# RWKV-7 block solve: gathers, order of the fronts and the tile of blocks

## What was changed

Five things change together. The tile UL becomes two tiles, used by turns. `blocks_z` is laid out with the directions inside the heads, so that four gathers of 64x4x16 return a solution instead of eight of 64x2x16. The fronts of pair m+2 stand at parts 0, 1, 3 and 4 of a level instead of 0 to 7. `send_front` and `send_solution` are split into a store and a gather. The gather of the first front's blocks follows its store at part 1; the gathers of the solution and of the second front's blocks are issued at part 5, and the weights' and inputs' fetches at part 6 instead of part 3.

```diff
--- before.py
+++ after.py
@@ -1526,7 +1526,7 @@
         self.lora = [self.small[:, i * TB:(i + 1) * TB] for i in range(3)]
-        self.UL = a.sb("UL", [2 * SOLVED, BLOCK, BLOCK])
+        self.UL = [a.sb(f"UL{i}", [2 * SOLVED, BLOCK, BLOCK]) for i in range(2)]
         self.Zb, self.prod = (a.sb(m, [SOLVED, BLOCK, BLOCK]) for m in ("Zb", "prod"))
         self.Zc = [a.sb(f"Zc{i}", [P, 4, BLOCK]) for i in range(2)]
@@ -1612,7 +1612,8 @@
     abk = lambda r: slots[r % SL][:, 0:(16 if own(r) else 8) * P].rearrange("p (m d n) -> p m d n", m=2, d=2)
     ab = lambda r, d, i: abk(r)[:, 0, d, head(i)]
     ak = lambda r, d, i: abk(r)[:, 1, d, head(i)]
-    U_s, L_s = first.UL[0:SOLVED, :, :], first.UL[SOLVED:2 * SOLVED, :, :]
+    U_of = lambda m: first.UL[m % 2][0:SOLVED, :, :]
+    L_of = lambda m: first.UL[m % 2][SOLVED:2 * SOLVED, :, :]
     Zb_s, prod_s, Zc_s = first.Zb, first.prod, first.Zc
     Zt_s = prod_s
     FR = [banks[:, i * 4 * P:(i + 1) * 4 * P] for i in D2]
@@ -1645,8 +1646,9 @@
     cleared = sem("cleared")
     pool_turn, pe_turn, act_turn = (Steps(sem(f"{e}_turn"), same(n)) for e, n in (
         ("pool", ["Z"]), ("pe", ["bk", "X"]), ("act", ["bk", "X"])))
-    a_out, blocks_in, z_out, z_in = (sem(n) for n in ("a_out", "blocks_in", "z_out", "z_in"))
-    GATHERS = 8 * 16
+    a_out, z_out, z_in = (sem(n) for n in ("a_out", "z_out", "z_in"))
+    blocks_in = [sem(f"blocks_in{i}") for i in range(2)]
+    GATHERS = 4 * 16
     z_outs = lambda m: 16 * sum(2 if own_pair(i) else 1 for i in range(m))
     END = LEVELS - 1
     pairs = lambda names: [names] * NM
@@ -1674,7 +1676,7 @@
     PARTS = [(n, part) for n in range(LEVELS) for part in (("T", "X", "Z") if n < END else ("T", "end"))]
     SCANS = [[(0, 0)], [(0, 1)], [(0, 2), (0, 3)], [(0, 4), (0, 5)], [(1, 0)], [(1, 1)], [(1, 2), (1, 3)], [(1, 4), (1, 5)]]
-    FRONTS = [[(0, 0)], [(0, 1)], [(0, 2)], [(0, 3)], [(0, 4), (1, 0)], [(1, 1), (1, 2)], [(1, 3)], [(1, 4)]]
+    FRONTS = [[(0, 0), (0, 1)], [(0, 2), (0, 3), (0, 4)], [], [(1, 0), (1, 1)], [(1, 2), (1, 3), (1, 4)], [], [], []]
     def walk(front, solve, turn, level, scan, prepare, prepared, end=lambda place: None):
@@ -1716,49 +1718,50 @@
     def place(m, d, rr, h):
-        at = ((2 * d + rr) * 2 + h) * NBLK
+        at = (((2 * d + rr) * 2 + h) if own_pair(m) else ((2 * rr + h) * 2 + d)) * NBLK
         return slice(at, at + NBLK)
-    def send_front(sp, r, n):
-        if n == FRONT - 1:
-            m, rr = r // 2, r % 2
-            sp.wait_ge(dve_front.sem, dve_front.value(r, last_of(r, 1)))
-            sp.dma_start(blocks_a[r, 0:P * 4 * P].rearrange("(j d x) -> j d x", d=2, x=2 * P),
-                         abk(r)[:, 0, :, 0:2 * P]).then_inc(a_out, 16)
-            if m:
-                sp.wait_ge(pool_solve.sem, pool_solve.whole(m))
-            sp.wait_ge(a_out, 16 * (r + 1))
-            by_block = blocks_a[r].rearrange("(b x) -> b x", b=NBLK)[:, 0:BLOCK * 4 * P]\
-                .rearrange("b (j h i) -> b j h i", h=4, i=P)
-            for d in D2:
-                tile = L_s if own(r) and d else U_s
-                for h in range(2):
-                    sp.dma_start(tile[place(m, d, rr, h), :, :], by_block[:, :, 2 * d + h, 0:BLOCK])\
-                        .then_inc(blocks_in, 16)
-    def send_solution(sp, m, part):
-        if part == len(STEPS) - 1:
-            sp.wait_ge(pool_solve.sem, pool_solve.whole(m + 1))
-            if own_pair(m):
-                for d, tile in enumerate((Zb_s, Zt_s)):
-                    q = slice(d * SOLVED // 2, (d + 1) * SOLVED // 2)
-                    sp.dma_start(blocks_z[m, d].rearrange("r h b n -> (r h b) n"),
-                                 tile[q, :, :].rearrange("p j i -> p (j i)")).then_inc(z_out, 16)
-            else:
-                sp.dma_start(blocks_z[m].rearrange("d r h b n -> (d r h b) n"),
-                             Zb_s[:, :, :].rearrange("p j i -> p (j i)")).then_inc(z_out, 16)
-            if m:
-                sp.wait_ge(pool_turn.sem, pool_turn.whole(2 * m))
-            sp.wait_ge(z_out, z_outs(m + 1))
-            for rr in range(2):
-                for d in D2:
-                    for h in range(2):
-                        src = blocks_z[m, d, rr, h].rearrange("(q b) (j i) -> (b j) q i", q=2, i=BLOCK)
-                        sp.dma_start(Zc_s[rr][half(h), 2 * d:2 * d + 2, :], src).then_inc(z_in, 16)
+    def send_front(sp, r):
+        sp.wait_ge(dve_front.sem, dve_front.value(r, last_of(r, 1)))
+        sp.dma_start(blocks_a[r, 0:P * 4 * P].rearrange("(j d x) -> j d x", d=2, x=2 * P),
+                     abk(r)[:, 0, :, 0:2 * P]).then_inc(a_out, 16)
+    def gather_blocks(sp, r):
+        m, rr = r // 2, r % 2
+        if m >= 2:
+            sp.wait_ge(pool_solve.sem, pool_solve.whole(m - 1))
+        sp.wait_ge(a_out, 16 * (r + 1))
+        by_block = blocks_a[r].rearrange("(b x) -> b x", b=NBLK)[:, 0:BLOCK * 4 * P]\
+            .rearrange("b (j h i) -> b j h i", h=4, i=P)
+        for d in D2:
+            tile = L_of(m) if own(r) and d else U_of(m)
+            for h in range(2):
+                sp.dma_start(tile[place(m, d, rr, h), :, :], by_block[:, :, 2 * d + h, 0:BLOCK])\
+                    .then_inc(blocks_in[m % 2], 16)
+    def send_solution(sp, m):
+        sp.wait_ge(pool_solve.sem, pool_solve.whole(m + 1))
+        if own_pair(m):
+            for d, tile in enumerate((Zb_s, Zt_s)):
+                q = slice(d * SOLVED // 2, (d + 1) * SOLVED // 2)
+                sp.dma_start(blocks_z[m, :, :, d].rearrange("r h b n -> (r h) b n"),
+                             tile[q, :, :].rearrange("p j i -> p (j i)")).then_inc(z_out, 16)
+        else:
+            sp.dma_start(blocks_z[m].rearrange("r h d b n -> (r h d b) n"),
+                         Zb_s[:, :, :].rearrange("p j i -> p (j i)")).then_inc(z_out, 16)
+    def gather_solution(sp, m):
+        if m:
+            sp.wait_ge(pool_turn.sem, pool_turn.whole(2 * m))
+        sp.wait_ge(z_out, z_outs(m + 1))
+        for rr in range(2):
+            for h in range(2):
+                src = blocks_z[m, rr, h].rearrange("d (q b) (j i) -> (b j) (d q) i", q=2, i=BLOCK)
+                sp.dma_start(Zc_s[rr][half(h), :, :], src).then_inc(z_in, 16)
     def mask_front(dve, r, n):
         tile = abk(r)
@@ -1790,14 +1793,14 @@
         done = lambda ins, name: pool_solve.done(ins, m, name)
         mine = lambda name: pool.wait_ge(pool_solve.sem, pool_solve.value(m, name))
-        U, right = U_s, slice(SOLVED // 2, SOLVED)
+        U, L, right = U_of(m), L_of(m), slice(SOLVED // 2, SOLVED)
         if part == 0:
-            pool.wait_ge(blocks_in, 2 * 4 * 16 * (m + 1))
+            pool.wait_ge(blocks_in[m % 2], 2 * 4 * 16 * (m // 2 + 1))
             if pool_turn.next:
                 pool.wait_ge(pool_turn.sem, pool_turn.next)
             between(pool)
             if own_pair(m):
-                done(pool.tensor_copy(U[right, :, :], L_s[right, :, :].rearrange("p j i -> p i j")), "upper")
+                done(pool.tensor_copy(U[right, :, :], L[right, :, :].rearrange("p j i -> p i j")), "upper")
                 mine("upper")
             if m:
                 pool.wait_ge(z_out, z_outs(m))
@@ -1858,8 +1861,15 @@
         for q in map(half, R2):
             sp.dma_start(same_s[q, :], at["same_block"][q, q]).then_inc(masks_in, 16)
-    begin = Begin(load_masks,
-                  lambda sp, what, r, n: send_front(sp, r, n) if what == "front" else send_solution(sp, r, n) if r == 0 else None,
+    def begin_sync(sp, what, r, n):
+        if what == "front" and n == FRONT - 1:
+            send_front(sp, r)
+            gather_blocks(sp, r)
+        if what == "solve" and r == 0 and n == len(STEPS) - 1:
+            send_solution(sp, 0)
+            gather_solution(sp, 0)
+    begin = Begin(load_masks, begin_sync,
                   lambda pool, what, r, n: None if what == "front" else solve_blocks(pool, r, n),
                   lambda dve, what, r, n: mask_front(dve, r, n) if what == "front" else None,
                   lambda pe, what, r, n: front_products(pe, r, n) if what == "front" else None)
@@ -1917,20 +1927,31 @@
                             sp.dma_start(level_s[q, d, :, :], at["levels"][d, 0:END, q, q].rearrange("l p n -> p l n"))\
                                 .then_inc(tables_in, 16)
-                    def scan(r, n):
-                        if r == FETCH_AT and n == 4:
+                    prep.sync_start(sp)
+                    def front(r, n):
+                        if n == FRONT - 1:
+                            send_front(sp, r)
+                            if r % 2 == 0:
+                                gather_blocks(sp, r)
+                    def level(m, n, part):
+                        if (n, part) == PARTS[5] and m + 1 < NM:
+                            gather_solution(sp, m + 1)
+                            if 2 * m + AHEAD + 1 < NR:
+                                gather_blocks(sp, 2 * m + AHEAD + 1)
```

(10 more changed lines are left out.)

## The program it belongs to

```python
def rwkv7_scan(r, decay, k, v, a_vec, b_vec, reverse):
    def step(S, inp):
        r_t, w_t, k_t, v_t, a_t, b_t = inp
        sa = jnp.einsum('bhvk,bhk->bhv', S, a_t)
        S = S * w_t[:, :, None, :] + sa[..., None] * b_t[:, :, None, :] + v_t[..., None] * k_t[:, :, None, :]
        return S, jnp.einsum('bhvk,bhk->bhv', S, r_t)
    ...
# rwkv7_bidirectional: 8 heads of 64, forward and backward, over 1024 and 512 tokens
for d, rev in enumerate((False, True)):
    y = y + rwkv7_scan(hs(r), hs(decay[:, :, d]), hs(k_dir[:, :, d]), hs(v), -kk, kk * hs(a[:, :, d]), rev)
```

## Where the time went without the edit

| | before |
|---|---|
| median of 3 runs | 980.28 us |
| the profiled execution's own time | 971.35 us |
| its span (slowest core) | 969.6 us |
| TensorE matmul busy | 792.3 us (82%) |
| VectorE busy | 530.8 us (55%) |
| ScalarE busy | 396.7 us (41%) |
| GpSimd busy | 193.2 us (20%) |
| mean granted TensorE clock, by core | 0.899 to 0.911 |

### Profiler output for the unedited kernel

One profiled execution on the slowest core, in us unless ns is written; L12 is line 12 of the kernel. 1 busy time (PEld: TensorE's weight loads), 2 busy tenths in 40 slices (PEclk: granted clock), 3 DMA queues, 4 the chain that ended last, 5 costly groups with the idle time before them and its releaser, 6 DMA issues. The chain is left out here.

```text
span 969.6 us, 19368 instructions; the slowest of 8 cores (959.7 to 969.6 us)
## 1 busy us (share of the span) xinstructions
PE 792.3 (82%) x7902; PEld 705.9 (73%) x7902; DVE 530.8 (55%) x986; ACT 396.7 (41%) x749; POOL 193.2 (20%) x401
## 2 busy tenths in 40 slices
PE   5999989998288957677855686289989799999995
PEld 4899979988154525555644565179989699999995
DVE  6833584777564117755633442156676776666443
ACT  5413342544221415655423232156544554444441
POOL 4311130122500341444324441300000200000001
PEclk9999997999579968988777887689989799999998
DMA  6515342432400112112120012223546355565551
GB/s 168 148 46 157 100 121 69 135 111 79 124 1 24 29 40 58 24 46 56 33 53 21 17 30 77 74 86 109 176 141 194 98 176 184 187 183 175 180 180 44
DMA packets 59029, 95.88 MB, mean 99 GB/s; under 512 B 28182, under 2 KB 35062, under 8 KB 58812
## 3 DMA queue, kind: packets, MB, share of 16 engines
q1 hardware_dynamic: 58556, 93.57, 32.2%
q0 software_dynamic: 384, 1.07, 0.4%
HBM read 81.35 MB, written 12.47 MB: 97 GB/s over the span
## 5 line engine op out<-in xcount | busy, mean ns | idle before, releaser
L87 PE MATMUL pr_u_ps<-pr_h_hi,pr_whi 128*128 128x258 f32 x456 | 134.8, 296 | 5.8 <-DVE pr_wlo L1148 3.2
L87 PE MATMUL fi_b<-en_h_hi,en_whi 128*128 128x256 f32 x448 | 129.8, 290 | 6.5 <-DVE en_h_lo L2561 5.5
L87 PE MATMUL pr_u_ps<-pr_h_lo,pr_whi 128*128 128x258 f32 x456 | 130.3, 286 | 0.0
L87 PE MATMUL pr_u_ps<-pr_h_hi,pr_wlo 128*128 128x258 f32 x456 | 130.2, 285 | 0.0
L197 DVE TENSOR_TENSOR en_wlo<-spare,en_whi 128x1024 fp32r<-128x1024 f32 (+1 forms) x100 | 119.3, 1198 | 16.6 <-ACT en_whi L192 13.5
L87 PE MATMUL fi_b<-en_h_hi,en_wlo 128*128 128x256 f32 x448 | 128.2, 286 | 0.0
L87 PE MATMUL fi_b<-en_h_lo,en_whi 128*128 128x256 f32 x448 | 128.2, 286 | 0.0
L192 ACT ACTIVATE en_whi<-spare 128x1024 fp32r<-128x1024 f32 (+1 forms) x100 | 102.9, 1031 | 23.0 <-PE fi_b L87 23.0
L87 PEld LDWEIGHTS pr_u_ps<-pr_h_hi,pr_whi 128*128 128x128 f32 x456 | 87.8, 193 | 8.7 <-DVE pr_wlo L1148 3.6
L87 PEld LDWEIGHTS fi_b<-en_h_hi,en_whi 128*128 128x128 f32 x448 | 87.3, 195 | 7.7 <-issue 6.9
L87 PEld LDWEIGHTS pr_u_ps<-pr_h_hi,pr_wlo 128*128 128x128 f32 x456 | 87.9, 193 | 0.7 <-issue 0.5
(11 more groups left out here) (348 smaller groups left out, 1878.7 us busy)
## 6 DMA issues: line engine op xcount, KB each, us to landing
spare<-w_rest SPq DMA_DIRECT2D x92, 512.0 KB, 4.0
pr_w<-w_in SPq DMA_DIRECT2D x21, 512.0 KB, 6.1
uT<-branches SPq DMA_DIRECT2D x9, 512.0 KB, 4.0
pp_work<-xT SPq DMA_DIRECT2D x16, 258.0 KB, 4.2
blocks_a<-rf_abk SPq DMA_DIRECT2D x12, 256.0 KB, 2.5
spare<-w_rest SPq DMA_DIRECT2D x8, 384.0 KB, 3.9
blocks_a<-rw_abk SPq DMA_DIRECT2D x8, 256.0 KB, 2.5
rf_abk<-uT SPq DMA_DIRECT2D x13, 128.0 KB, 2.7
```

Source lines behind the costliest of these rows:

```text
L87: mm = pe.matmul(out, w[a](k), x[b](k), start=start and k == 0 and part == 0, stop=stop and k == kt - 1 and part == 2)
```

## Expected

From about 470 to 625 us a loop of SyncE's queue, DMAs and GpSimd, no compute engine, sets the pace; 980 - 30 (four intervals, 7.5 each) - 16 (fifth) - 8 (before 470 us) = 926 us, between 910 and 946.

## On the chip

The edit saved 5.0% of the run time.

The changed kernel takes 927.18 us (median of 4 runs, 922.23 to 930.56), beside 978.25 us before (median of 4 runs). The ratio is 0.9501, 95% interval 0.9416 to 0.9585: faster by 51 us. In some executions of these kernels the cores of one die have a lower clock than the others, down to 0.8, and the time is longer, by up to some 50 us; the ratios leave these out. The profiled execution took 930.56 us, with a span of 928.8 us on core 7, the slowest. The rows shown before came from core 3, whose span was 969.6 us and is 915.5 us now; what follows compares core 3 with core 3.

The account below looks back on a forecast made before the run.

Parts of the forecast that it names:

- TensorE waits for Zd; a shorter loop shows in the time: 470 to 625 us: TensorE waits 54.5 us over five intervals; its own 19.6 us stays below the shortened loop's 21.4 us.
- The blocks land in the other tile an iteration earlier, which takes their wait out of the loop: Late intervals: GpSimd's solve can begin right behind its two Zd operations, at 501.5 instead of 509.3 us, 7.8 us sooner.
- Four gathers for eight give 1 us: Return of the solution in the loop: up to 2.5 us less, counted as 1 us since each gather has twice the pieces.
- I charge 1.3 us for SyncE's new waits: Added per loop: the queue stands at part 4 for VectorE's second front, and the solution may leave behind first-front gathers.
- The last interval comes down to the same loop, 16 us: Fifth interval before 625 us, with a 17.5 us wait for Zd: should come down to the 21.4 us loop, about 16 us.
- 8 us as a guess for the stretch with the preparation: Three intervals before 470 us, where loads stand behind fronts in the same queue: 8 us off, as a guess.
- Nothing behind 625 us changes: The kernel's remainder after 625 us: no change in time counted.

## Afterwards

### Why the prediction came out right, and which of its steps did not

The forecast was 926 us, between 910 and 946; measured were 927.18 us. The total was right, its terms were off in opposite ways, and one reason was wrong.

**Main cause.** In the second half of the recurrence the kernel went round a loop of SyncE's queue, DMAs and GpSimd, not at TensorE's pace. The change shortens that loop in two ways, of about equal weight over the whole kernel. With the fronts and gathers back in their old places, all else as changed, the kernel took 950.94 us, and not 927.18; with the solution returned in eight gathers again, 950.54 us; with the new order as the only change, 952.5 us, beside 975.79 us before. So the order is worth about 2.4% and four gathers for eight about 2.6%. They do not work in the same stretches, by the starts of Zd on core 3 (us):

| stretch on core 3 | before | order alone | four gathers, two tiles, old order | the change |
|---|---|---|---|---|
| first to fifth Zd (preparation beside) | 115.8 | 111.7 | 105.2 | 100.6 |
| fifth to ninth Zd (four intervals) | 118.8 | 103.5 | 111.3 | 96.6 |
| ninth to tenth Zd | 36.3 | 25.2 | 36.3 | 22.4 |

**"TensorE waits for Zd; a shorter loop shows in the time": right.** TensorE's wait for Zd between 440 and 640 us on core 3 fell from 54.5 to 21.0 us, and that core's span from 969.6 to 915.5 us.

**"The blocks land in the other tile an iteration earlier, which takes their wait out of the loop": wrong in its reason.** In one interval (Zd at 478.08 and 502.50 us on core 3, 500.09 and 529.00 before) the solve did start 2.4 us behind Zd instead of 9.2, and 6.6 us sooner on average over four intervals, for 7.8 forecast. But with a single tile, and each gather waiting for the solve before it, the kernel took 923.24 us, no slower than with two. The old gathers never stood waiting for the tile: they left at 505.52 us, 15 us ahead of that solve's end but long behind the previous one's. They stood behind the solution's gathers and behind a front's store and its landing in one queue. Moving them cured that. In the new order the release of a single tile did become the last condition for a first front's gather in five of seven intervals, but the queue had nothing ready to send behind it: the solution's store waited for the same solve.

**"Four gathers for eight give 1 us": too small.** From the first gather's issue to Zd it is 4.0 us for 6.6 before, so 2.6 us in that interval and 2.4 on average over four. Part of it is lost again, since the solution's stores take longer in the new layout (2.94 us from store to gathers for 2.01); by the table the four gathers are worth 1.7 to 1.9 us in each of the four intervals. The 256 pieces of one new gather took the queue no longer (0.63 us) than the 128 of an old one. The prediction let twice the pieces eat most of the gain.

**"I charge 1.3 us for SyncE's new waits": too small, and the largest miss in the loop.** In that same interval the solution's store leaves 4.1 us behind the solve's end, since SyncE first waits for the landing of the first front's store (issued 489.47, gather 493.79) and issues four gathers. Another 0.9 us goes between that store and the solution's gathers. The second front's store, which now stands between, is not the cause: with the fronts in their old places the same distance is 2.94 us, and with the old layout in the new order 2.20 us, so it is the new layout. That is 4.9 us. The interval adds up: 28.9 - 6.8 (solve starts sooner) - 2.6 + 4.9 = 24.4, as measured, where the forecast had 21.4. This interval is one of the two worst, though. On average over the four intervals it is 29.7 - 6.6 - 2.4 + 2.7 + 0.8 = 24.2: the new waits took 3.5 us and not 1.3, and four intervals gave 22.1 us and not 30. Taking the first of these waits away, by moving that gather behind the solution's, gave 921.13 us, not told apart from the change: the store left 10.8 us sooner over four intervals, but the solves started 8.9 us later, as the blocks were gathered later.

The Trainium skill, in "DMA: Bandwidth & Descriptors", section "Anatomy of one DMA — SWDGE (gpsimd) path", states that DMA engines never wait on semaphores, so that any such wait sits on the issuing sequencer. By that statement a wait for one transfer delays every later one of the queue, and the trace agrees: the finished solution lay 4.1 us, 2.3 of them while SyncE waited for a front's store to land and 1.8 while it issued that front's gathers.

**"The last interval comes down to the same loop, 16 us": nearly right, 14.0 us.** Before, 1 MB of fetches was issued between the solution and the last fronts; it now stands behind their gathers. With the fronts and gathers in their old places this interval took 36.3 us again: the last front's gather left 7.4 us behind its store, with the 1 MB on its way ahead of it.

**"8 us as a guess for the stretch with the preparation": too small, 15.2 us.** The forecast's reason was loads that stood behind fronts in the same queue. VectorE's wait for them, 18.9 us in three, is gone, and TensorE's fell from 11.1 to 2.1 us. But this alone does not give the 15.2 us: with the new order and still eight gathers VectorE's wait is gone too and TensorE's is 2.1 us, yet the stretch is only 4.1 us shorter, and TensorE waits 10.5 us for Zd there, for 2.0 before. With four gathers in the old order it is 10.6 us shorter. So the shorter return of the solution, which the forecast counted only in the late intervals, gives the larger part here. The first interval there became longer, from 17.0 to 24.2 us: the solution's store now stands behind the first front's store and gathers and leaves at 368.42 us, 357.26 before.

**"Nothing behind 625 us changes": not contradicted.** The profiled execution is 3.1 us shorter there (341.8 us behind the tenth Zd for 344.9), but with a single tile, and else as changed, the same stretch took 345.2 us. On core 3 the misses of 8 and 2 us too much and of 7 and 3 us too little cancel. The forecast also counted from 980 us, where a fourth run moved the median before to 978.25: it had a gain of 54 us, 51 were measured. That the sum was right to 1 us is luck on top of a mechanism that was right in the main.

### What to carry to other kernels

When an engine waits on small DMAs issued by one sequencer, write down that queue's program order and what each wait in it stands for: the cost is what lies behind an unmet wait, not the transfer. Put stores early, their dependent gathers after all that can go out meanwhile, and put no wait for one chain in front of the ready work of another. Before giving a buffer a second copy, look whether its release is the last condition to be met, and if it is, whether anything behind it in the queue was ready. Before the change it never was the last; in the new order it mostly was, and nothing ready stood behind it, so the second tile gave nothing. Fewer DMAs pay even with as many pieces, where their issue lies in the loop; look also at what the new layout costs on the other side, the store.

### What the runs showed of the hardware

The issue of a small gather on SyncE's queue took 0.63 us whether it had 128 or 256 pieces of 64 bytes (5.09 us for eight, 2.54 us for four); with eight in the new order it rose to 0.72 and 0.75 us (5.75 and 6.01 us). The gathers of blocks, of 8 partitions, took 0.44 us each (1.74 us for four). Two stores of 32 KB from 32 partitions each took 0.32 and 0.42 us to issue where they wrote one stretch of HBM each, and 0.70 and 0.62 us where each wrote four; from the first of them to the dependent gather it was 2.0 and 2.9 us.

A store of 256 KB was waited for 2.2 to 2.6 us in the late intervals before (core 3, 469 to 565 us), up to 4.0 us with the preparation beside, and 6.0 us behind a load of 1 MB (issued 589.23, dependent gather 595.20). In one interval of the changed kernel it was 4.3 us (issued 489.47, gather 493.79); why is open. The Trainium skill, in "DMA: Bandwidth & Descriptors", section "Anatomy of one DMA — SWDGE (gpsimd) path", gives about 2.0 us as the fixed cost of a DMA issued by GpSimd, most of it the receipt of the last write. The solution's store before, which SyncE issued, agrees with it (520.36 to the gather at 522.37); the 4.3 us are above it.

In the changed kernel's profiled execution two cores ran at a lower granted clock in the first 353 us, where nothing was changed. Busy times by stretch, the column PEclk, of cores 5, 6 and 7:

```profile
0.00:353.00 353.00, 302.60 (x1932) 256.88 (x1932) 195.04 (x332) 125.28 (x193) 86.22 (x116) 0.92 0.30 90
...
0.00:353.00 353.00, 311.71 (x1922) 266.58 (x1923) 194.20 (x328) 124.64 (x191) 82.78 (x100) 0.86 0.30 90
...
0.00:353.00 353.00, 309.98 (x1919) 265.53 (x1920) 192.60 (x328) 124.49 (x191) 80.08 (x92) 0.86 0.30 90
```

Core 7 began its first Zd at 361.23 us, core 3 at 354.14, and it stayed 13 us behind at the end. Those two cores set that run's 930.56 us; in the two fastest runs of the changed kernel (922.23 and 925.75 us) their mean clock was 0.915 to 0.923 like the others'. The lower clock went by a pair of cores and not by the die: between 200 and 225 us of the profiled execution cores 6 and 7 had 0.81, and the six others, cores 4 and 5 of the same die among them, 1.00. With a single tile, with the old order and with the order alone the same two cores had 0.81 there too, and the others 1.00. What lowers it is open.
